# A decoder trunk on eight cores: block order at the start, places of small buffers, the tail, and squared tiles summed on GpSimd

**Trace summary.** How to read it: one execution, slowest core, us unless ns; L and a number is a source line. 1 busy time by engine, 2 the same in 40 slices (tenths; PEclk the granted TensorE clock), 3 DMA queues, 4 the chain that set the end, 5 groups by cost and what they waited for, 6 DMA issues and landing times.

```text
span 2674.5 us, 34780 instructions; the slowest of 8 cores (2663.4 to 2674.5 us)
## 1 busy us (share of the span) xinstructions
PE 2610.7 (98%) x14264; PEld 1272.2 (48%) x14264; DVE 1161.5 (43%) x1978; ACT 750.2 (28%) x1306; POOL 290.8 (11%) x406
## 2 busy tenths in 40 slices
PE   7899999999999999999999999999999999999997
PEld 2454444445454544444444444444444454444443
DVE  3332232586852523226732324247665324232376
ACT  2211101354851111125631010133224311101265
POOL 2100000002400000001600000000000000000034
PEclk9899999999999999999999999999999999999998
DMA  8132221034233221231031222111311322222103
GB/s 198 24 52 34 38 39 28 22 49 92 50 61 51 44 33 32 35 53 30 14 59 32 38 38 36 25 25 24 65 33 28 70 40 34 34 37 40 32 9 134
DMA packets 60815, 120.97 MB, mean 45 GB/s; under 512 B 8816, under 2 KB 29424, under 8 KB 60656
## 3 DMA queue, kind: packets, MB, share of 16 engines
q0 software_dynamic: 34560, 92.42, 21.1%
q1 hardware_dynamic: 26096, 26.33, 3.3%
HBM read 197.00 MB, written 11.18 MB: 78 GB/s over the span
## 4 chain that ended last, share of the span: by engine, by line
PE 90%; DVE 7%; ACT 2%; DMA 1%; issue 1%; POOL 0%; SPq 0%; DVEq 0%; ACTq 0%; POOLq 0%
PE ps L496 90%; DVE h L475 2%; DVE scr L468 1%; DVE x L475 1%; ACT L459 1%; DVE x L468 1%; ACT scr L459 0%; DVE scr L475 0%; DMA o_pool_s<-xo 0%; DVE v L1031 0%; DVE v L468 0%; ACT nrs L459 0%; DMA x<-xT 0%; DVE us L475 0%; DVE pb L475 0%
## 5 line engine op out<-in xcount | busy, mean ns | idle before, releaser
L496 PE MATMUL ps<-h,ring 128*128 128x512 bf16 (+1 forms) x9120 | 1713.4, 349 | 17.2 <-DVE h L475 11.9
L496 PEld LDWEIGHTS ps<-h,ring 128*128 128x128 bf16 x9120 | 820.1, 98 | 890.1 <-DVE h L475 23.6
L459 ACT ACTIVATE scr<-ps 128x512 f32<-128x512 f32 (+1 forms) x673 | 356.3, 534 | 1539.7 <-PE ps L496 1526.7
L496 PE MATMUL ps<-hid,ring 128*128 128x512 bf16 (+1 forms) x3840 | 712.5, 347 | 5.0 <-ACT scr L459 2.6
L468 DVE TENSOR_TENSOR hid<-ps,scr 128x512 bf16<-128x512 f32 (+1 forms) x440 | 269.1, 612 | 981.8 <-PE ps L496 976.1
L496 PEld LDWEIGHTS ps<-hid,ring 128*128 128x128 bf16 x3840 | 344.4, 98 | 371.3 <-ACT scr L459 3.6
L475 DVE SCALAR_TENSOR_TENSOR x<-ps,x 128x512 f32<-128x512 f32 (+1 forms) x480 | 283.9, 609 | 282.5 <-PE ps L496 280.1
L516 POOL DMA_DIRECT2D ring<-wts x233 | 123.6, 536 | 2238.8 <-PE ps L496 2160.2
L475 DVE SCALAR_TENSOR_TENSOR h<-x,par,nrs 128x512 bf16<-128x512 f32 (+1 forms) x320 | 226.4, 753 | 65.6 <-ACT nrs L459 65.6
L459 ACT ACTIVATE h<-x 128x512 bf16<-128x512 f32 (+1 forms) x248 | 135.5, 566 | 166.4 <-DVE x L475 115.4
L468 POOL TENSOR_TENSOR x<-x,scr 128x512 f32<-128x512 f32 (+1 forms) x80 | 101.9, 1286 | 80.1 <-DVE scr L475 80.0
(11 more groups left out here) (75 smaller groups left out, 587.5 us busy)
## 6 DMA issues: line engine op xcount, KB each, us to landing
ring<-wts POOLq DMA_DIRECT2D x92, 512.0 KB, 5.1
ring<-wts POOLq DMA_DIRECT2D x64, 256.0 KB, 4.9
ring<-wts POOLq DMA_DIRECT2D x64, 224.0 KB, 4.1
ring<-wts POOLq DMA_DIRECT2D x12, 768.0 KB, 8.7
x<-xT SPq DMA_DIRECT2D x32, 256.0 KB, 5.7
yT<-x SPq DMA_DIRECT2D x32, 256.0 KB, 2.0
ys<-yst SPq DMA_DIRECT2D x32, 68.0 KB, 2.5
pt<-pT POOLq DMA_DIRECT2D x4, 544.0 KB, 16.2
```

What stands on the lines that cost most here:

```text
L459: S.op("act", lambda e: e.activation(out=out, in_=in_, func=func, **kw), reads=rd, writes=[out])
L496: ins = e.matmul(ps_ap, l, r, start=st, stop=sp)
```

**Timings so far.**

| | us |
|---|---|
| median of 3 timed runs | 2807.28 |
| lowest to highest of them | 2678.33 to 2918.97 |
| the profiled execution | 2676.04 |
| its span on the slowest core | 2674.5 |
| TensorE busy (PE) | 2610.7, 98% of the span |
| VectorE busy (DVE) | 1161.5, 43% |
| ScalarE busy (ACT) | 750.2, 28% |
| GpSimd busy (POOL) | 290.8, 11% |
| PE in the chain of waits | 90% |

**Reference program.**

```python
def rmsnorm(x, g):
    inv = lax.rsqrt(jnp.mean(xf * xf, axis=-1, keepdims=True) + NORM_EPS)
    return (xf * inv * g).astype(x.dtype)

def trunk(x, p, ...):
    for i in range(DEPTH):                      # DEPTH = 2
        x = x + 0.5 * swiglu(rmsnorm(x, norm_ffn[i, 0]), w_ffn_gate_up[i, 0], w_ffn_down[i, 0])
        h = rmsnorm(x, norm_mix[i])
        if i % 2 == 0:                          # pooling mixer | Conformer convolution
            mix, sp, sd = even_mixer(h, ...)    # proj = h @ w_in; multi-scale pooling;
                                                # depthwise conv (31), layernorm, silu; concat @ w_out
        else:
            mix, ss = odd_mixer(h, ...)         # (gb * conv3(gc * xv)) @ w_out
        x = x + mix
        x = x + 0.5 * swiglu(rmsnorm(x, norm_ffn[i, 1]), w_ffn_gate_up[i, 1], w_ffn_down[i, 1])
        gate = jax.nn.sigmoid(rmsnorm(x, norm_ple[i]) @ w_ple_gate[i])
        emb = rmsnorm(p[i] @ w_ple_proj[i], norm_ple_proj[i])
        x = x + gate * emb
    return rmsnorm(x, norm_final), new_pool, new_dw, new_sc
```

**Patch.** The order of the first part of the first feed-forward is blocks first for its first two tiles, and the norms of blocks 3 and 4 are listed at other places. The tiles uf and xo, from which parts of the new states are stored, get other addresses, and the tiles pb, stp0, ptail and o_dp are laid side by side, so that two f32 tiles acc can lie over them. In the last loop of the even mixer GpSimd adds up the squared tiles of blocks 0 to 3 and writes the sum over tile 0 of h; the norm then has one matmul with ones for these blocks (nsq=1) and a longer delay. In the last stage the addition to x is VectorE's, squares follow one tile later rather than three, the norm of block b-1 is listed after tile 1, a Ln on ScalarE is issued ahead of the end, and the sums of the last two blocks stand ahead of their scalings.

```diff
--- before.py
+++ after.py
@@ -382,8 +382,12 @@
     YCAT = alloc("ycat", [128, 8, TCOLS], BF16, at=z0)
     STP = alloc("stp", [128, 3, 15 * NS], F32, at=z0)
     UFX = []
-    for i_, o_ in enumerate((z3, z0 + 2 * 15 * NS * 4, z0 + 2 * 15 * NS * 4 + 1024)):
-        UFX.append((alloc(f"uf{i_}", [128, 128], F32, at=o_), alloc(f"xo{i_}", [128, 128], F32, at=o_ + 512)))
+    uf0_off = cur[0]
+    cur[0] += 512
+    st_b = 15 * NS * 4
+    for i_, (o_, o2_) in enumerate(((uf0_off, z0 + 2 * st_b), (z0 + 3 * st_b, z0 + 3 * st_b + 512),
+                                    (z0 + st_b, z0 + st_b + 512))):
+        UFX.append((alloc(f"uf{i_}", [128, 128], F32, at=o_), alloc(f"xo{i_}", [128, 128], F32, at=o2_)))
     HLD = [alloc(f"hld{i_}", [128, 512], F32, at=z0 + 6 * TCOLS * 2 + i_ * 2048) for i_ in range(4)]
     UC = alloc("uc", [128, CG, UCC], BF16, at=z1)
     ucs_off = z1 + CG * UCC * 2
@@ -407,12 +411,15 @@
     CMASK, QMASK = MASKS[:, 0:128], MASKS[:, 128:256]
     WPG = alloc("wpg", [128, 2, 256], BF16)
     RC = alloc("rc", [128, 16], F32)
+    ZTAIL = alloc("ztail", [128, 8, 2], F32)
+    NPB = 3
+    acc_off = cur[0]
+    PB = [alloc(f"pb{i}", [128, 512], BF16) for i in range(NPB)]
+    STP0 = alloc("stp0", [128, 15 * NS], F32)
     PTAIL = alloc("ptail", [128, 4, 16], F32)
-    ZTAIL = alloc("ztail", [128, 8, 2], F32)
-    STP0 = alloc("stp0", [128, 15 * NS], F32)
     O_DP = alloc("o_dp", [128, 4, 30], F32)
-    NPB = 3
-    PB = [alloc(f"pb{i}", [128, 512], BF16) for i in range(NPB)]
+    ACC = [alloc(f"acc{i}", [128, 512], F32, at=acc_off + i * 2048) for i in range(2)]
+    assert acc_off + 4096 <= cur[0]
     SCW = 528
     NRS = [alloc(f"nrs{i}", [128, 512], F32) for i in range(2)]
     NSCR = (top - cur[0]) // (SCW * 4 + (-SCW * 4) % 64)
@@ -598,7 +605,7 @@
                 return
             _run(pend.pop(0))
 
-    def push_norm(b, gname, SQ, delay=2.0, split=False, own=False):
+    def push_norm(b, gname, SQ, delay=2.0, split=False, own=False, nsq=8):
         c0, n = BLOCKS[b]
         final = gname == "norm_final"
         box = []
@@ -606,13 +613,13 @@
         def stats():
             S.label = "norm_" + gname
             pb = bank()
-            (mm_split if split else mm_group)(pb[:, 0:n], [(ONES[:, :], SQ[:, c, c0:c0 + n]) for c in range(8)])
+            (mm_split if split else mm_group)(pb[:, 0:n], [(ONES[:, :], SQ[:, c, c0:c0 + n]) for c in range(nsq)])
             rs = NRS[nrs_i[0] % 2]
             nrs_i[0] += 1
             inv_sqrt(rs[:, 0:n], pb[:, 0:n], NORM_EPS, 1.0 / D)
             box.append(rs)
         tag = (stage[0] - own, b)
-        pend.append([tag, pet[0] + delay, stats])
+        pend.append([tag, pet[0] + delay, stats, True])
 
         def mk(c):
             def scale():
@@ -622,7 +629,7 @@
                     dma("sp", d_yT[:, c, c0:c0 + n], X[:, c, c0:c0 + n], "ysem")
             return scale
         for c in range(8):
-            pend.append([tag, 0.0, mk(c)])
+            pend.append([tag, 0.0, mk(c), False])
 
     def square(SQ, c, b):
         c0, n = BLOCKS[b]
@@ -725,7 +732,8 @@
             if first and pi == 0:
                 order = [(0, 0), (1, 0), (0, 1), (1, 1)]
                 order += [(t, b) for t in range(2, nt) for b in range(2)]
-                order += [(t, b) for t in range(nt) for b in range(2, NB)]
+                order += [(t, b) for b in range(2, NB) for t in range(2)]
+                order += [(t, b) for t in range(2, nt) for b in range(2, NB)]
             elif pi == 0:
                 order = lead_order(nt, 3)
             else:
@@ -745,7 +753,7 @@
                 if first and pi == 0:
                     if oi == 1:
                         squares_two(1)
-                    for b_ in {1: (1,), 12: (2,), 16: (3, 4)}.get(oi, ()):
+                    for b_ in {1: (1,), 12: (2,), 14: (3,), 16: (4,)}.get(oi, ()):
                         push_norm(b_, next_first, H, delay=0.0, split=(b_ == 1), own=True)
                 tick(4)
                 if last[t] == oi:
@@ -1045,8 +1053,12 @@
             for mo in range(8):
                 out_item(mo, b, range(4, 8) if b < NB - 1 else range(8))
                 square(H, mo, b)
+                if mo and b < SB:
+                    c0, n_ = BLOCKS[b]
+                    acc, sq = ACC[b % 2][:, 0:n_], H[:, mo, c0:c0 + n_]
+                    tt("pool", acc if mo < 7 else H[:, 0, c0:c0 + n_], acc if mo > 1 else H[:, 0, c0:c0 + n_], sq, ALU.add)
                 tick(2, 0)
-            push_norm(b, next_g, H, delay=5.0)
+            push_norm(b, next_g, H, delay=14.0 + 4 * b if b < SB else 5.0, nsq=1 if b < SB else 8)
         for k in range(8):
             W.done(("oute", k))
 
@@ -1103,6 +1115,8 @@
         stage[0] += 1
         S.label = f"ple{l}"
         wp = W.get(("plep", l)).rearrange("p (k n) -> p k n", k=2)
+        fin = next_g == "norm_final"
+        lag = 1 if fin else 3
         sqq = []
         for b in range(NB):
             c0, n = BLOCKS[b]
@@ -1115,19 +1129,32 @@
                 th, t1 = scratch(), scratch()
                 act(th[:, 0:n], pz[:, 0:n], AF.Tanh, scale=0.5)
                 dve_stt(t1[:, 0:n], th[:, 0:n], 1.0, pe_[:, 0:n], ALU.add, ALU.mult)
-                tt("pool", X[:, mo, c0:c0 + n], X[:, mo, c0:c0 + n], t1[:, 0:n], ALU.add)
+                tt("dve" if fin else "pool", X[:, mo, c0:c0 + n], X[:, mo, c0:c0 + n], t1[:, 0:n], ALU.add)
                 sqq.append((mo, b))
-                if len(sqq) > 3:
+                if len(sqq) > lag:
                     square(HID, *sqq.pop(0))
                 if b == NB - 1:
                     W.done(("pleg", l, mo))
-                if b and mo == 3:
-                    push_norm(b - 1, next_g, HID, delay=4.0 if b < NB - 1 else 1.0)
-                tick(2, NB if next_g == "norm_final" else 1)
+                if fin:
+                    if mo == 1 and 0 < b < NB - 1:
+                        push_norm(b - 1, next_g, HID, delay=1.0)
+                    if b == NB - 1 and mo == 7:
+                        act(RC[:, 15:16], RC[:, 0:1], AF.Ln)
+                    tick(2, NB)
+                else:
+                    if b and mo == 3:
+                        push_norm(b - 1, next_g, HID, delay=4.0 if b < NB - 1 else 1.0)
+                    tick(2, 1)
             if b == NB - 1:
                 while sqq:
                     square(HID, *sqq.pop(0))
-        push_norm(NB - 1, next_g, HID, delay=1.0)
+        if fin:
+            push_norm(NB - 2, next_g, HID)
+            push_norm(NB - 1, next_g, HID)
+            i_ = [i for i, st in enumerate(pend) if st[3]]
+            pend.insert(1, pend.pop(i_[1]))
+        else:
+            push_norm(NB - 1, next_g, HID, delay=1.0)
         W.done(("plep", l))
 
     next_first = "norm_ffn00"
```

**Estimate beforehand.** TensorE, busy for 98% of the span, was taken to set the end. From the profiled 2676.0 us, 11 + 5 + 6 + 8 = 30 us come off, 2 us allowed for what returns: 2648 us, range 2634 to 2668.

**After the run.** Change in run time: -0.37%.

The changed kernel takes 2666.96 us (median of 20 runs), the kernel before 2678.67 us (median of 20). The ratio is 0.9963, 95% interval 0.9955 to 0.9970: faster by 0.4%, beyond the measurement's doubt, and some 10 us rather than the 28 that were forecast.

A forecast was written before the change was run, and what follows sets the result against it.

The forecast's parts named there:

- The start: First feed-forward: new order needs blocks 3 and 4 later, ending TensorE's stops and slow matmuls; about 11 us removed.
- The transfer of xo: Even mixer: moving xo ends VectorE's 6.00 us wait and TensorE's 5.40 us stop; part may return on ScalarE; 5 us.
- The norm behind the even mixer: Seven fewer ones matmuls in each of four blocks, 28 x 0.216 = 6 us saved on TensorE.
- 28 adds at that rate end near 760. [...] so with the later delays nothing should wait: Even mixer's norm: GpSimd's adds at 1.24 us each finish before TensorE needs block 3 near 775; no waits.
- The way to the other side, 2735 us: GpSimd's slower adds delay norms and weights; TensorE stops before every feed-forward block, 40 us or more; chance of slower 0.04.
- The end: Last stage: adds on VectorE, sums ahead of scalings, table loaded early; about 8 us off the 6.59 us wait and finish.

**Why the prediction was right about the start and wrong about the sum.**

The kernel went from 2678.7 to 2667.0 us; 2648 had been forecast, with 2634 to 2668 as its range. The direction was right, the gain less than half of the 28 us. The main cause: the sums on GpSimd, counted as 6 us saved, cost about 13, because beside the adds a scaling on VectorE took 1.13 us in place of 0.745 and the later places left the scalings less time, so TensorE stopped for VectorE. With the sums and their delays taken out, the eight matmuls with ones put back and everything else of the change kept, the kernel took 2654 us. The numbers of matmuls below count TensorE's from the start of the program.

- **The start, 11 us forecast: right, 13 us.** With the first two tiles run block by block TensorE's two stops (6.78 and 2.94 us) went, and so did the slow matmuls after them. Measured on the slowest core at the end of the first feed-forward; over the median core it is 12.2 us.
- **The transfer of xo, 5 us forecast: right in kind, too small.** With xo at another address VectorE no longer waits for it. On the slowest core 8 us came off between the end of the first feed-forward and the pooling items, 5.4 on the median core. The forecast took TensorE's stop of 5.40 us and took some off for new waits, of which none shows on TensorE. It left out what it had counted at the start: after the stop 24 matmuls took 7.60 us, and 5.34 where there is no stop, so 2.3 us more came off.
- **The norm behind the even mixer, 6 us forecast as a gain: wrong, a loss of 12.4 us between matmuls 3760 and 4050.** The step that failed is "28 adds at that rate end near 760. [...] so with the later delays nothing should wait". It asked only whether GpSimd's sums would be in time. They were: the last was done at 743 us and read at 765. What it left out is VectorE, which scales eight tiles for every block and stands between the sum and TensorE. Three kernels take the loss apart, one step each.
  - First, the adds themselves: the same 16 scalings took 17.5 us beside them and 11.3 without, in the same order of work. Without the adds the stretch from matmul 3571 to 4050 was 8.4 us shorter, 101.9 against 110.3, and the kernel took 2658.3 us against 2667.0. (With eight matmuls, the old places and 28 adds that nothing waits for it took 2668.5 us, against 2654 without them.)
  - Second, the later places. The longer delay of block 0 moved its scalings from full tiles, whose four matmuls take 0.86 us, on to the short tiles of block 4, which take 0.45 us. Two scalings and an addition take VectorE 1.9 us there even undisturbed, so the PSUM banks fill up. The ones matmul of block 2 moved from ahead of block 1 to one tile into it, that of block 3 from two tiles into block 1 to one tile into block 2, so their scalings had less time. With the old places as well the stretch was 6.4 us shorter, and the kernel took 2653.5 us against 2658.3.
  - Third, the seven matmuls that went had not been idle weight: block 1's eight scalings ran behind them, and without them TensorE waited for VectorE 1.4 us ahead of block 1 and 1.7 us for banks. With one matmul in place of eight, no adds and the old places the stretch was only 2.4 us shorter than with all eight matmuls, and the kernel took 2653.5 against 2654: 6 us of TensorE's time gave 2.4 there and under 1 in the kernel's time. Where the difference went behind matmul 4050 is open; it is no more than the traces differ there anyway.
- **The way to the other side, 2735 us, had its chain half right.** It had TensorE stopping before the blocks of the feed-forward and running slowly after a stop; both came, 13.0 us of stops and 2.9 us of slow matmuls after the longest. It blamed late sums and late weights, and neither was late. Its cause, the slower pace of a shared stretch, was written down for GpSimd and not for VectorE. Its price does not follow from its terms either: 40 us on 2676 are 2716, and no working leads to 2735.
- **The end, 8 us forecast: wrong, none.** The step "should take about 8 us off, of which VectorE's fuller queue may keep some" counted the 6.59 us stop before the last sum as a gain. It went, and counted from matmul 13799 the last matmul does come some 4 us sooner than with the old tail put back (both without the sums on GpSimd). But it would come 9.1 sooner if TensorE did not arrive at the last tiles 5 us later. Three tiles go at VectorE's pace, 2.65 us a tile against 2.16 of TensorE's ten matmuls, now that the addition is VectorE's too (1.5 us); two sums each wait some 1.05 us for a square that had waited for VectorE's addition (2.1 us); and VectorE holds up the short tiles of block 4 by 1.5 us more. And putting both sums ahead of both scalings leaves 16 scalings in one run of 7.5 us behind the last matmul, where the old order had hidden block 3's eight in the stop and behind the last sum; from the last matmul to the end it is 11.9 us now and was 7.2. With the old tail the kernel took 2654.3 and 2655.1 us, with the new one 2654.4 and 2654.5.

In numbers, for the slowest core of each kernel: 13.0 + 8.0 - 12.4 and small changes on the long way to the end give the 9.2 us by which the span fell. With the forecast's own 11 + 5 + 6 + 8 the two last terms are wrong by 18 and by 8, and the first two made up for 5 of it. About 1.5 us gained between matmuls 4050 and 13799 (1.2 on the median core) have no explanation here; kernels with the same code there differ by as much.

**What to carry to other kernels.**

Work that goes from the busiest engine to an idle one must be priced at the third engine, the one that shares memory or order with both: here 28 adds on an idle GpSimd made VectorE's scalings half as dear again, and VectorE was the one TensorE waited for. A few matmuls taken from a pipelined chain count only if what ran behind them still has cover; ask what the next engine was doing in that time. And a wait at the very end is worth its length only if nothing useful was being done in it: follow the chain from the last matmul to the last store in the new order before counting it.

**What the runs showed of the hardware.**

- A scalar_tensor_tensor on VectorE with two 128x512 f32 operands in SBUF took 0.745 us alone and 1.13 us (mean of 16) beside GpSimd's adds, 1.34 us where these read f32 tiles only. A tensor_tensor on VectorE with one of its two operands in PSUM took 0.68 us in all of them. GpSimd's adds rose too, from 1.16 to 1.36 us and more. The Trainium skill, "SBUF — State Buffer", section "Who interferes with whom", says that a VectorE instruction with two SBUF inputs contends with a GpSimd instruction that reads SBUF, and that one with at most one SBUF input, outside VectorE's two-port modes, does not; the traces agree with both halves.
- After a stop of 3.66 us TensorE's next 16 matmuls ran at the lower of its two clocks, 1.2 GHz: windows of the changed kernel before, in and after that stretch (busy of PE, PEld, DVE, ACT, POOL, then the granted clock as a share of 2.4 GHz, the DMA engines' share and GB/s).

```profile
736.00:743.00 7.00, 7.00 (x34) 3.03 (x31) 5.59 (x6) 4.43 (x6) 6.24 (x6) 1.00 0.00 0
746.80:752.80 6.00, 5.96 (x15) 2.14 (x16) 0.00 (x0) 1.88 (x2) 0.00 (x0) 0.51 1.04 154
753.00:760.00 7.00, 7.00 (x34) 3.20 (x33) 5.65 (x9) 3.70 (x5) 0.00 (x0) 1.00 1.00 137
```
